# Per-expert gather, bias tables skewed through DRAM, and finer pieces in a two-block transformer of 256 tokens

**Trace summary.** The page is one execution under the profiler, slowest core; times in us unless marked ns, Lnnn a source line. Parts: engine busy times, 40 slices in busy tenths (PEclk is TensorE's granted clock), DMA queues, the critical chain, the costliest instruction groups (busy, mean ns, idle before and its releaser), DMA issues.

```text
span 2635.5 us, 26842 instructions
## 1 busy us (share of the span) xinstructions
PE 2174.7 (83%) x11540; PEld 1120.3 (43%) x11540; DVE 530.0 (20%) x966; ACT 252.8 (10%) x567; POOL 29.9 (1%) x60
## 2 busy tenths in 40 slices
PE   6986887885678778778777655589989999989998
PEld 5543342431234334334333111146556655445665
DVE  0143212322210110110111211124310031063002
ACT  1131100100000000000000000012110020061000
POOL 0000000000000000000000000000000020000000
PEclk9998998898899889999989988989999999999999
DMA  7581899989999999999999999974194431124440
GB/s 272 209 348 52 350 409 424 393 359 426 421 421 416 419 421 416 420 419 414 417 410 416 424 424 425 415 291 160 35 313 150 159 120 64 64 81 143 146 158 32
DMA packets 146332, 781.00 MB, mean 296 GB/s; under 512 B 11155, under 2 KB 66170, under 8 KB 93490
## 3 DMA queue, kind: packets, MB, share of 16 engines
q1 hardware_dynamic: 139880, 769.45, 72.6%
q10 hardware_dynamic: 6346, 9.95, 1.2%
HBM read 778.29 MB, written 1.07 MB: 296 GB/s over the span
## 4 chain that ended last, share of the span: by engine, by line
PE 59%; DMA 31%; DVE 5%; issue 2%; ACT 2%; SPq 1%; ACTq 0%; POOL 0%; POOLq 0%; DVEq 0%
PE ps L285 16%; DMA ring<-in_mlp_w 10%; DMA ring<-in_w_down 10%; PE ps L2109 8%; PE ps L2116 8%; DMA ring<-in_w_gate 7%; PE ps L1741 4%; PE ps L1872 4%; PE ps L1713 3%; PE ps L316 3%; PE ps L413 2%; PE ps L1718 2%; PE ps L1752 2%; SPq L218 1%; DVE expert_work L1769 1%
## 5 line engine op out<-in xcount | busy, mean ns | idle before, releaser
L1713 PE MATMUL ps<-ring,xe 128*32 128x512 f32 x2048 | 297.4, 648 | 136.1 <-DMA ring<-in_w_up 55.4
L1741 PE MATMUL ps<-ring,expert_work 128*32 128x512 f32 x1408 | 225.5, 707 | 30.6 <-DMA ring<-in_w_down 19.4
L1718 PE MATMUL ps<-ring,xe 128*32 128x256 f32 x2048 | 204.4, 465 | 2.2 <-issue 2.2
L1713 PEld LDWEIGHTS ps<-ring,xe 128*32 128x32 f32 x2048 | 58.1, 113 | 252.3 <-issue 89.2
L1718 PEld LDWEIGHTS ps<-ring,xe 128*32 128x32 f32 x2048 | 73.7, 112 | 174.0 <-issue 174.0
L1741 PEld LDWEIGHTS ps<-ring,expert_work 128*32 128x32 f32 x1408 | 61.2, 123 | 186.8 <-issue 126.1
L1727 PE MATMUL ps<-cst,expert_work 128*128 128x128 f32 x96 | 24.9, 430 | 138.6 <-DVE expert_work L1775 138.6
L1872 PE MATMUL ps<-ring,h 128*128 128x512 f32 x256 | 115.8, 606 | 14.5 <-DMA ring<-in_mlp_w 14.5
L1864 PE MATMUL ps<-hT,ring 128*128 128x256 f32 x512 | 114.8, 382 | 10.9 <-DMA ring<-in_mlp_w 10.9
L2109 PE MATMUL ps<-mlp_x_hT,ring 128*128 128x256 f32 x512 | 114.2, 383 | 2.0 <-DVE mlp_x_hT L364 2.0
L2109 PE MATMUL ps<-mlp_n_hT,ring 128*128 128x256 f32 x512 | 112.6, 379 | 1.8 <-DVE mlp_n_hT L364 1.8
(11 more groups left out here) (397 smaller groups left out, 2095.0 us busy)
## 6 DMA issues: line engine op xcount, KB each, us to landing
ring<-in_w_gate SPq DMA_DIRECT2D x128, 1408.0 KB, 18.7
ring<-in_w_up SPq DMA_DIRECT2D x128, 1408.0 KB, 19.0
ring<-in_w_down SPq DMA_DIRECT2D x112, 1536.0 KB, 23.6
ring<-in_mlp_w SPq DMA_DIRECT2D x96, 1024.0 KB, 8.4
ring<-in_ada_w SPq DMA_DIRECT2D x32, 1536.0 KB, 10.7
ring<-in_w_in SPq DMA_DIRECT2D x8, 1536.0 KB, 21.9
ring<-in_na_w_qkv SPq DMA_DIRECT2D x12, 1024.0 KB, 8.2
ring<-in_w_down SPq DMA_DIRECT2D x16, 512.0 KB, 24.0
```

The source lines that it names most:

```text
L1713: nc.tensor.matmul(ps[32 * j:32 * j + 32, up, :], xe[:, k, :], w[:, :, 4 * j:4 * j + 4], start=(k == 0), stop=(k == KC - 1))
L1718: last = nc.tensor.matmul(ps[32 * j:32 * j + 32, 2, 256 * up:256 * up + 256], xe[:, k, :], two, start=(k == 0 and not up), stop=(k == KC - ...
L1741: last = nc.tensor.matmul(ps[32 * j:32 * j + 32, 1 + half, :], hgT[:, at:at + 32], w[:, (c - c0) * D + 512 * half:(c - c0) * D + 512 * hal ...
```

**Starting point.**

| | before |
|---|---|
| median of three runs | 2629.41 us (2628.11 to 2633.45) |
| the profiled execution | 2637.34 us, span 2635.5 us |
| TensorE matmul busy | 2174.7 us (83%) |
| VectorE, ScalarE, GpSimd busy | 530.0, 252.8, 29.9 us |
| moved by DMA | 781.00 MB, mean 296 GB/s |
| chain by engine | PE 59%, DMA 31%, DVE 5% |
| mean granted TensorE clock | 0.946 |

**Computes.**

```python
def expert_choice_ffn(h, w_router, w_gate, w_up, w_down):
    B, S, D = h.shape                       # 1, 256, 1024
    cap = EC_K * S // N_EXPERTS             # 32 tokens for each of 16 experts
    aff = jax.nn.softmax((h @ w_router).astype(jnp.float32), axis=-1)
    g, idx = lax.top_k(aff.transpose(0, 2, 1), cap)
    ...
    def run_expert(args):
        wg, wu, wd, ie, ge = args           # 1024x2816, 1024x2816, 2816x1024
        xe = h[b_rows, ie]
        he = jax.nn.silu(xe @ wg) * (xe @ wu)
        return (he @ wd) * ge[..., None].astype(h.dtype)

    ye = lax.map(run_expert, (w_gate, w_up, w_down, idx, g))
    return jnp.zeros_like(h).at[b_idx, idx].add(ye)

# block one
bias = jnp.take(bias_a, t5_bucket(kpos[None, :] - qpos[:, None]), axis=0)
# neighbourhood attention, layer two of the second model
dr = rs + jnp.arange(kr, dtype=jnp.int32) - r + NA_WIN_ROWS - 1
bias = jnp.take(rpb_cols, dr, axis=1).transpose(0, 2, 1, 3).reshape(NA_HEADS, GRID_W, kr * GRID_W)
```

**Patch.** In block one, five of the fourteen vectors and the constants are loaded first, the weights are queued when these six loads have landed, and the other nine vectors are loaded later. The two token tiles are normalised on two engines. The bias table is written to DRAM as 128 equal rows and read with a step of one row less one element, and the same is done with the table of neighbourhood attention; the flips on TensorE go. The gather is done expert by expert: one in front of the first, and that of the next expert during the down projection, with the selection copied and weighed on GpSimd. Context work between the pieces is placed later and in more parts, and the context's output projection releases each of its three pieces after use.

```diff
+            def pe(self, pe, free=None, beside=None, lo=0, hi=None):
                 depth = len(self.jobs[0].mms)
-                for k in range(depth):
+                for k in range(depth)[lo:hi]:
+                    if beside is not None:
+                        beside(k)
                     for i, j in enumerate(self.jobs):
                         if k == 0 and free is not None:
                             free(pe, i)
...
-        run_v = Run(cjobs)
+        run_v = Run(cjobs[0:1])
...
-            pe.wait_ge(rows_loaded, 16 * 15)
+            pe.wait_ge(rows_loaded, 16 * 6)
             run_v.pe(pe)
             run_v.finished(pe)
-            pe.wait_ge(v1.sem, v1.at("h1"))
+            pe.wait_ge(v1.sem, v1.at("h0"))
+            pe.wait_ge(a1.sem, a1.at("h1"))
             run_h.pe(pe)
...
+            def beside(k):
+                if k == 1:
+                    for n in (8, 9, 10, 11):
+                        run_p.out_of(pe, n)
+                    pe.wait_ge(later_loaded, 16 * 9)
+                    run_v2.pe(pe)
+            run_pv.pe(pe, free, beside)
...
+            sp.wait_ge(rows_loaded, 16 * 6)
             feed(sp, SLOTS)
             sp.dma_start(cx[:, :, :], A["ctx_2"].rearrange("b (t p) d -> p (b t) d", p=P)).then_inc(cx_loaded, 16)
 
             run_b.finished(sp)
             sp.dma_start(table_dram, plog[0:12, :]).then_inc(t1, 16)
             sp.wait_ge(t1, 16)
-            src = bass.AP(tensor=table_dram.tensor, offset=table_dram.offset, ap=[[1, P], [512, 12], [1, WIN]])
+            src = bass.AP(tensor=table_dram.tensor, offset=table_dram.offset, ap=[[0, P], [1, 12 * 512]])
+            sp.dma_start(table_rows, src).then_inc(t1, 16)
+            sp.wait_ge(t1, 32)
+            src = bass.AP(tensor=table_rows.tensor, offset=table_rows.offset + P - 1, ap=[[12 * 512 - 1, P], [512, 12], [1, WIN]])
             sp.dma_start(window[:, :, :], src).then_inc(win_loaded, 16)
...
+            load_rows(rows[0:5], rows_loaded)
             load(hot[0:32, :], A["bucket_hot"], table_loaded)
             load(plog[0:12, :], A["pattern_log"], table_loaded)
             load(rel_b[0:32, :], A["rel_bias"], table_loaded)
...
+            act.wait_ge(x_loaded[0], 16)
+            nc.scalar.activation(junk, x[:, 0, :], ACT.Square, accum_out=small[:, 0:1]).then_inc(a1.sem, a1("sq0"))
             act.wait_ge(v1.sem, v1.at("var"))
             nc.scalar.activation(small[:, 0:NT], small[:, 0:NT], ACT.Sqrt).then_inc(a1.sem, a1("sd"))
+            act.wait_ge(v1.sem, v1.at("inv"))
+            nc.scalar.activation(h[:, 1, :], x[:, 1, :], ACT.Identity, scale=small[:, 1:2]).then_inc(a1.sem, a1("h1"))
+            run_h.ev(act, "act")
+            load_rows(rows[5:], later_loaded)
...
-        run_w1 = Run([Job([((P, 0, WIN), flip, window[:, n, :], True, True, False, None)],
-                          *turn(n, window[:, n, :], cols=WIN)) for n in range(12)], (2, 3, 4, 5))
         att1 = FirstAttention(units, probs1, probsT1, fill)
         @block.tensor
         def _(pe):
-            pe.wait_ge(win_loaded, 16)
             run_p.finished(pe)
             run_pv.finished(pe)
-            run_w1.pe(pe)
-            run_w1.finished(pe)
...
-        CTX_AFTER = {(0, 4): ("dq", "dkv"), (1, 2): ("uq",), (1, 8): ("ukv",), (3, 6): ("o",)}
+        CTX_AFTER = {(0, 8): ("dq",), (0, 11): ("dkv",), (1, 2): ("uq",), (1, 8): ("ukv",),
+                     (3, 6): ("o0",), (3, 9): ("o1",), (3, 12): ("o2",)}
...
-        def gather_jobs():
-            jobs = []
-            for c in range(KC):
-                mms = [((P, 0, 512), h[:, t, c * P:(c + 1) * P], sel[:, t, :, :].rearrange("p e s -> p (e s)"),
-                        t == 0, t == NT - 1, False, None) for t in range(NT)]
-                ev, on = turn(c, xeT[:, c, :], vc(V_N2 + c))
-                jobs.append(Job(mms, ev, on))
-            for e in range(0, N_EXPERTS, 2):
-                mms = [((P, 256 * d + t * P, 256 * d + t * P + P), selg[:, t, e + d, :, :].rearrange("p j s -> p (j s)"),
-                        ident, True, True, True, None) for d in range(2) for t in range(NT)]
-                ev, on = turn(e // 2, gT[:, e:e + 2, :].rearrange("p e s -> p (e s)"))
-                jobs.append(Job(mms, ev, on))
-            return jobs
-
-        run_g = Run(gather_jobs(), (0, 1, 2, 3, 4, 5, 6, 7))
+        def gather_mms(chosen, lo):
+
+            return [((P, lo + c * CAP, lo + c * CAP + CAP), h[:, t, c * P:(c + 1) * P], chosen(t), t == 0, t == NT - 1, False, None)
+                    for c in range(KC) for t in range(NT)]
+
+        def gathered(bank):
+            gain = vcol[:, V_N2:V_N2 + KC].rearrange("p (c o) -> p c o", o=1).to_broadcast([P, KC, CAP])
+            return nc.vector.tensor_tensor(xe[:, :, :], bank[:, 0:KC * CAP].rearrange("p (c s) -> p c s", c=KC), gain, ALU.mult)
+
+        run_g = Run([Job(gather_mms(lambda t: sel[:, t, 0, :], 0), gathered, "dve")])
...
-            link(dve, last)
-            for t in range(NT):
-                s4 = sel[:, t, :, :].rearrange("p e (o s) -> p e o s", o=1).to_broadcast([P, N_EXPERTS, 4, CAP])
-                a4 = aff[:, t, :].rearrange("p (e o q) -> p e o q", o=1, q=1).to_broadcast([P, N_EXPERTS, 4, CAP])
-                last = nc.vector.tensor_tensor(selg[:, t, :, :, :], s4, a4, ALU.mult)
...
-        buf = {"hT": hT, "qT": view(h, KC, S), "qpe": sb("c_qpe", [NT, 512], ex), "qpeT": sb("c_qpeT", [4, S], ex)}
+        buf = {"hT": hT, "qT": sb("c_qT", [KC, S], ex), "qpe": sb("c_qpe", [NT, 512], ex), "qpeT": sb("c_qpeT", [4, S], ex)}
...
-        run_wo = Run(square_jobs(buf["qT"], ids_c["o"], 1, gB), CB)
+        wo_used = sem("ctx_w_o_used")
+        run_wo = Pass(square_jobs(buf["qT"], ids_c["o"], 1, gB), CB, 1, wo_used)
...
+                if i == 2 * KC + 1:
+                    pe.wait_ge(weighed_ready, e + 1)
+                    for (_, lo, hi), lhsT, rhs, start, stop, _, _ in gather_mms(lambda t: chosen[:, t, :], 0):
+                        nc.tensor.matmul(ps[:, 3, lo:hi], lhsT, rhs, start=start, stop=stop)
+                    for t in range(NT):
+                        last = nc.tensor.transpose(ps[:, 3, S + t * P:S + t * P + P],
+                                                   weighed[:, t, :, :].rearrange("p j s -> p (j s)"), ident)
+                    last.then_inc(gathered_out, 1)
             pe.wait_ge(gs_ready, e + 1)
+            pe.wait_ge(xe_ready, e + 2)
...
+            dve.wait_ge(gathered_out, e + 2)
+            gathered(ps[:, 3, :]).then_inc(xe_ready, 1)
+            nc.vector.tensor_copy(gs[:, :], ps[:, 3, S:2 * S]).then_inc(gs_ready, 1)
...
-                if at == (0, 1):
+                if at == (0, 6):
                     pe.wait_ge(cx_loaded, 16)
                     lat.run_t.pe(pe)
-                elif at == (0, 4):
-                    lat.pe_down(pe)
+                elif at == (0, 8):
+                    lat.pe_down(pe, 0, NT)
                 elif at == (0, 11):
+                    lat.pe_down(pe, NT)
+                elif at == (0, 15):
                     lat.pe_norm(pe)
...
-                    run_wo.pe(pe)
+                    run_wo.pe(pe, hi=3)
+                elif at == (3, 9):
+                    run_wo.pe(pe, lo=3, hi=6)
+                elif at == (3, 12):
+                    run_wo.pe(pe, lo=6)
...
             run_g.finished(pool)
+            nc.gpsimd.memset(own[:, :, :], 0.0).then_inc(gathered_out, 1)
             with pool.Fori(0, N_EXPERTS) as e:
-                pool.wait_ge(e_sc, e + 1)
-                nc.gpsimd.tensor_copy(xe[:, :, :], xeT[:, :, bass.ds(e * CAP, CAP)]).then_inc(xe_ready, 1)
-                nc.gpsimd.tensor_copy(gs[:, :], gT[:, bass.ds(e, 1), :].rearrange("p o s -> p (o s)")).then_inc(gs_ready, 1)
+                pool.wait_ge(gathered_out, e + 1)
+                nc.gpsimd.tensor_copy(chosen[:, :, :], sel[:, :, bass.ds(e + 1, 1), :].rearrange("p t o s -> p t (o s)"))
+                nc.gpsimd.tensor_copy(own[:, :, 0:CAP], sel[:, :, bass.ds(e, 1), :].rearrange("p t o s -> p t (o s)"))
+                nc.gpsimd.tensor_copy(own[:, :, CAP:CAP + 1], aff[:, :, bass.ds(e, 1)]).then_inc(own_ready, 1)
+                pool.wait_ge(own_ready, e + 1)
+                for t in range(NT):
+                    mine = own[:, t, 0:CAP].rearrange("p (o s) -> p o s", o=1).to_broadcast([P, 4, CAP])
+                    gate = own[:, t, CAP:CAP + 1].rearrange("p (o s) -> p o s", o=1).to_broadcast([P, 4, CAP])
+                    last = nc.gpsimd.tensor_tensor(weighed[:, t, :, :], mine, gate, ALU.mult)
+                last.then_inc(weighed_ready, 1)
...
+            rpb = A["na_rpb_2"]
+            src = bass.AP(tensor=rpb.tensor, offset=rpb.offset, ap=[[0, GRID_W], [1, NA_HEADS * RPB_N]])
+            sp.dma_start(rpb_rows, src).then_inc(rpb_stored, 16)
...
-            def pe(self, pe):
-                pe.wait_ge(window_loaded, 32)
-                self.runs[0].pe(pe)
-                self.runs[0].finished(pe)
```

(97 more changed lines are left out.)

17 lines of the change are left out of this document (removed).

**Outcome.** Run time went down by 1.4%.

The changed kernel takes 2595.32 us (median of four runs, 2592.51 to 2596.47); the kernel before took 2631.43 us beside it (2628.11 to 2633.74). The ratio is 0.9859, 95% interval 0.9842 to 0.9877, so 36 us or 1.4% less. The two profiled spans are 2635.5 and 2593.1 us. They lie 42.4 us apart, some 6 us more than the medians, because the profiled execution of before was itself 6 us above its median.

A forecast was written before the change was run, and what follows sets the result against it. The prediction took engines to bound the chain up to the first expert matmul and weight transfers at 418 GB/s from there. Its sum was 2629.4 - 39 - 10 + 2 - 1, about 2581 us, range 2564 to 2606.

The forecast's parts named there:

- The forecast for this part: Ahead of the first expert: loads, flips, weighed one-hot rows and gather together were to save 39 us.
- Its rule: Up to the first expert matmul engines bound the chain and the ring fills, so each microsecond saved there is kept in full.
- the finer context work: Inside the experts, finer context pieces should give back about half of 10 and 9 us of lost transfer time: 10 us.
- The start of the projections: Six loads with weights behind them land at about 7 us, not 19.5; with two norms still to run, 10 us off.
- The twelve flips of the first attention's tables: Ahead of the first expert, flips of the relative tables, 7.99 us and one eviction, go: 8.5 us off.
- the weighed one-hot rows: Ahead of the first expert, these rows, 4.51 us, go: 4.5 us off.
- The gather was put at 16 us: Ahead of the first expert, 15.44 and 3.51 us shrink to one expert's sixteen narrow matmuls, estimated at 3 us.
- the gather and the tables' copies: Gather and two transposes in each of 16 experts, plus DRAM copies of the tables: charged 2 us.
- mostly within its spare time: In each of 16 experts, about 4 us of gather and transposes on TensorE should cost little, TensorE being busy 387.22 of 490 us.
- The flips of the second model's tables: In the second block, flips beside a layer norm go: counted as 1 us off.
- The strongest way to the other side: Gather waits on GpSimd and VectorE hold the ring 4 us at 16 expert ends: 64 us lost, near 2645; slower 0.03.

**Why the prediction came out as it did.**

Predicted were 2581 us, 2564 to 2606, after 2629.4; measured were 2595.32. The time lies in the range and the direction was right. The gain was 36 us where 48 were forecast.

The main cause of the measured gain is that the first expert starts 39.9 us earlier, at 224.8 us and not at 264.7, and that what lies behind it gives little of this back: the 16 experts took 1446.2 us before and 1449.9 after, and the rest of the kernel 6.4 us less. The forecast for this part was 39. Its rule, that time saved ahead of the first expert is kept, holds in both profiles, but the equal time of the experts is made of two changes that cancel. With the gather alone put back ahead of the experts they took 1434.1 us: the finer context work and the rest of the change take 12 us off them, and the gather inside puts 16 on.

In the last eleven experts the transfers are at their highest rate, with means of 415 to 422 GB/s in the changed kernel. The Trainium skill (Perfetto Trace Analysis, "Roofline") puts the ceiling of one core at about 435 GB/s for its 16 DMA engines. This case's trace agrees, with these means just below it.

The terms of the 39 us:

- The start of the projections was put at 10 us and measured 10.9. The projections themselves ran 2.9 us shorter, for which the forecast had no term. With the hold of the weights taken away alone, the start moved back by only 2.1 us and the kernel took 2596.25 us. So that part of the change, which the forecast took as one cause with the six loads, is the small one.
- The twelve flips of the first attention's tables were put at 8.5 us and measured 8.7, the weighed one-hot rows at 4.5 and measured 4.5.
- The gather was put at 16 us and measured 12.9. Its sixteen narrow matmuls were estimated at 3 us and took 7.05. The same 32 matmul records take 3.76 us inside an expert. In front of the first expert TensorE had been busy for 2.47 of 12 us, and its granted clock there and in the gather is 0.50, the 1.2 GHz level. The Trainium skill (TensorE: Matmul & The Clock Gate, "Part 1: The HAM clock gate") says that an idle array falls to half its clock. The trace agrees with this 0.50 and with the near factor of two in the durations.

That the sum comes out at 39.9 against 39 is in part luck: the 3.1 us missing from the gather are made up by the projections' 2.9 us.

The step that failed is the sum inside the experts, forecast as 10 us gained by the finer context work and 2 lost to the gather and the tables' copies; measured, the experts became 3.7 us longer. The two terms were not equally wrong. The finer context work is worth what was forecast as long as no gather stands beside it: with the gather alone put back ahead of the experts, the first five took 441.0 us, against 451.4 with the coarse work, which is 10.4 us. With the gather inside, only the context work put back in coarse blocks cost 4.4 us in those five and nothing in the total (2592.87 us).

What failed is the sentence that about 4 us more in each of 16 experts lie "mostly within its spare time". That was read from TensorE's busy time in experts with context MLP work, 387 of 490 us, and carried over to all. Idle is not spare. In the seven experts with MLP work of the kernel before, TensorE was idle 137 us, but only 44.6 us of this were waits for weights; 60.8 us were waits for VectorE's hidden activations, which lie on the same chain as the matmuls. In these seven the sentence nearly held: the 44.6 us had room for 29.3 us of gather, of which 26.5 were hidden, and it cost 5.5 us in one profile and 2.3 in another. In the five experts with context attention it cost 13.6 us of its 20.9: the finer context work had left only 15.5 us of waits for weights there, where the kernel before had 29.3, and with the gather 8.9 us remained. With the gather issued twice the kernel took 2669.61 us, 74 more. With the same gather moved into the wait for VectorE it took 2583.22 us, 12 fewer, close to the forecast.

The forecast also had no term for the clock. The granted clock fell to 0.50 during the gather in three of the 16 experts of the changed kernel, which took 97 to 100 us where the others of their kind took 90 to 93, and in all 16 with the gather issued twice. How much of the gather's price this is, and of the 12 us that its move gained, was not tried.

So the gather expert by expert, which was the largest term of the forecast, nets almost nothing where it was put. It starts the first expert 14.3 us earlier (226.8 and 241.1 us), and the kernel is 2.8 us faster than with the gather put back (2594.60 and 2597.37 us in the same comparison, with ranges that touch).

The flips of the second model's tables were put at 1 us, on the reading that they lie beside a layer norm. They did, but they outlasted it and the context stream's transposes stood behind them: the stretch from the last MLP matmul to the next projections fell from 18.2 to 12.4 us. That these 5.8 us, forecast as 1, offset part of what the experts lost is luck as well.

The strongest way to the other side, 64 us lost at 16 expert ends, did not come; but it named the right place. With another 4 us per expert, from the gather issued twice, it came about: that kernel is 1.26% slower than the kernel before.

**What to carry to other kernels.**

Before work is moved into an engine's idle time, split that idle time by what ended it, stage by stage. Only waits for the resource that limits the stage are spare; waits for another engine's answer in the same chain are part of the limit, unless the new work is placed exactly inside them. Two parts of one change can claim the same spare time. When a chain and the transfers are within a few per cent of each other, a saving on one side and a cost on the other do not add: each has to be undone alone to be seen.

**What the runs showed of the hardware.**

- The same 32 records of 128x32 float32 matmuls took 7.05 us at a granted clock of 0.50 and 3.76 us inside an expert.
- The granted clock can fall while TensorE is issuing matmuls without a pause. During the doubled gather, 64 records with 32 moving columns each, it fell to 0.50 in 16 of 16 experts, for 6.8 to 13.7 us; during the single gather, 32 such records, in three of 16 in one profile.
- In the run with the doubled gather 3.8 us more of TensorE work in each expert, counted at the full clock, lengthened an expert by 4.9 us on average, with the mean granted clock of the stretches at 0.86 to 0.89 in place of 0.91.
- The clock also fell in the wait for VectorE: in expert 0 of the changed kernel it was 0.50 from 284 to 296 us. The first 24 matmul records of the down projection took 6.13 us, and 45 records behind the gather, at a clock of 1.00, took 5.34 us.
- In this kernel it made no measurable difference whether 12.6 MB of weights were queued beside six small loads or behind them (2596.25 and 2595.32 us), though the small loads landed 2.3 us later among them.
